# Order of the last pair of heads, place of two final norms, and seven of the last unit's V rows moved to VectorE

### Which function is being tuned?

```python
# x: (128 tokens, 1024); eid: (128, heads, 16) picked experts
g = jax.nn.softmax(fv, axis=-1)
hpre = jnp.einsum('bd,bhkd->bhk', xb, u_tab[eid])
a = jax.nn.gelu(hpre, approximate=False) * g
h = h + jnp.einsum('bhk,bhkd->bd', a, v_tab[eid])
...
y = _rmsnorm(h, p['norm_final'])
```

### What was edited?

The last pair of heads of layer 1 is taken in the order third tile, short tile, fourth tile, so that the last two units, 70 and 71, are the fourth tile with one head each. The final norms and stores of the third and the short tile move among the dots of units 70 and 71; the fourth tile alone is normed after the last V row. In unit 71 the V rows 1, 3, 5, 7, 9, 11 and 13 are added by VectorE, and TensorE takes the other nine.

```diff
@@ -80,6 +80,7 @@
 PER_LAYER = 36
 SLOTS = 2 * PER_LAYER
 DVE_ROWS = (5, 9, 15)
+LAST_ROWS = (1, 3, 5, 7, 9, 11, 13)
 SHARED = range(2, 51)
 
 
@@ -91,7 +92,7 @@
         self.packed = tile == FULL
         first = 16 * layer + 8 * group + 2 * pair
         self.heads = (first, first + 1) if self.packed else (first + i,)
-        self.dve_rows = DVE_ROWS if number in SHARED and not self.packed else ()
+        self.dve_rows = LAST_ROWS if number == SLOTS - 1 else DVE_ROWS if number in SHARED and not self.packed else ()
         self.rows = [k for k in range(TOPK) if k not in self.dve_rows]
         self.first = self.packed or i == 0
         self.last = self.packed or i == 1
@@ -102,10 +103,9 @@
     for layer in range(2):
         for group in range(2):
             for pair in range(HEADS // 2):
-                for tile in (2 * group, 2 * group + 1):
-                    out += [Slot(len(out) + i, layer, group, pair, tile, i) for i in range(2)]
-                if group:
-                    out.append(Slot(len(out), layer, group, pair, FULL, 0))
+                last = layer and pair == HEADS // 2 - 1
+                for tile in ((2, FULL, 3) if last else (2, 3, FULL)) if group else (0, 1):
+                    out += [Slot(len(out) + i, layer, group, pair, tile, i) for i in range(1 if tile == FULL else 2)]
     return out
 
 
@@ -124,7 +124,8 @@
 GATE_IN = {(3, 1): 0, (4, 1): 1, (5, 1): 2, (7, 1): 3, (8, 1): 4, (9, 1): 5}
 MIX_IN = {(3, 10): 0, (4, 10): 1, (6, 2): 2, (7, 10): 3, (8, 10): 4, (10, 1): 5}
 NORM_IN = {10: 2, 11: 3, 12: 4, 30: 5, 31: 6, 48: 7, 50: 8, 51: 9}
-FINAL_IN = {54: 0, 56: 1}
+FINAL_IN = {54: 0, 56: 1, 70: 2, 71: FULL}
+FINALS = (0, 1, 2, FULL, 3)
 
 
 def turned_before(q, half):
@@ -672,14 +673,14 @@
 
             def store(t):
                 n = P if t < FULL else LAST
-                sp.wait_ge(y_ready2, t + 1)
+                sp.wait_ge(y_ready2, FINALS.index(t) + 1)
                 sp.dma_start(io["y"][t * P:t * P + n, :], H[0:n, t, :]).then_inc(y_stored, 16)
 
             store(0)
             load_pair(14)
             store(1)
             load_pair(15)
-            for t in range(2, TILES):
+            for t in FINALS[2:]:
                 store(t)
             sp.wait_ge(y_stored, 16 * TILES)
             sp.wait_ge(win_out, 16 * 5)
@@ -1021,7 +1022,7 @@
                 dve.tensor_scalar(rt[0:n, t, 0:1], rt[0:n, t, 0:1], 1.0 / D, EPS, ALU.mult, ALU.add).then_inc(last_ms, 1)
 
             def final_scale(t, n):
-                dve.wait_ge(last_root, t + 1)
+                dve.wait_ge(last_root, FINALS.index(t) + 1)
                 rsqrt_refined(rt[0:n, t, 2:3], rt[0:n, t, 1:2], rt[0:n, t, 0:1], rt[0:n, t, 3:4])
                 dve.scalar_tensor_tensor(H[0:n, t, :], H[0:n, t, :], rt[0:n, t, 2:3], GAINF[0:n, :], ALU.mult, ALU.mult)\
                    .then_inc(y_ready2, 1)
@@ -1160,9 +1161,9 @@
                 if j in FINAL_IN:
                     if k == 5:
                         dve.wait_ge(gainf_in, 16)
-                        final_square(FINAL_IN[j], P)
+                        final_square(FINAL_IN[j], tokens(FINAL_IN[j]))
                     if k == 9:
-                        final_scale(FINAL_IN[j], P)
+                        final_scale(FINAL_IN[j], tokens(FINAL_IN[j]))
                 if j == 0:
                     first_slot(k)
 
@@ -1201,7 +1202,8 @@
                         dot(j, k)
                         between(j, k)
                 weigh(SLOTS - 1)
-                flush(SLOTS - 2)
+                for k in SLOT[-1].dve_rows:
+                    add_row(SLOTS - 1, k)
                 flush(SLOTS - 1)
 
             def route_first(j):
@@ -1227,10 +1229,8 @@
             route_first(0)
             dve.wait_ge(sinks_in, 16)
             slots()
-            for t in range(2, TILES):
-                n = P if t < FULL else LAST
-                final_square(t, n)
-                final_scale(t, n)
+            final_square(3, P)
+            final_scale(3, P)
 
         @block.scalar
         def _(act):
@@ -1581,7 +1581,7 @@
                 if k == 3 and j in NORM_IN:
                     root(NORM_IN[j])
                 if k == 7 and j in FINAL_IN:
-                    final_root(FINAL_IN[j], P)
+                    final_root(FINAL_IN[j], tokens(FINAL_IN[j]))
                 if k == 15 and j == 0:
                     root(1)
                     xt_copy(1)
@@ -1592,7 +1592,7 @@
                     attend(*step)
 
             def final_root(t, n):
-                act.wait_ge(last_ms, t + 1)
+                act.wait_ge(last_ms, FINALS.index(t) + 1)
                 act.activation(rt[0:n, t, 1:2], rt[0:n, t, 0:1], ACT.Sqrt).then_inc(last_root, 1)
 
             def slots():
@@ -1621,8 +1621,7 @@
             sigmoid_whole(1)
             act.wait_ge(fold_in, 16)
             slots()
-            for t in range(2, TILES):
-                final_root(t, P if t < FULL else LAST)
+            final_root(3, P)
 
         @block.tensor
         def _(pe):
```

### Where does the old version spend its time?

The page is one execution under the profiler, slowest core; times in us unless marked ns, Lnnn a source line. Parts: engine busy times, 40 slices in busy tenths (PEclk is TensorE's granted clock), DMA queues, the critical chain, the costliest instruction groups (busy, mean ns, idle before and its releaser), DMA issues.

```text
span 3438.4 us, 29178 instructions
## 1 busy us (share of the span) xinstructions
PE 2765.8 (80%) x7825; PEld 1310.0 (38%) x7825; DVE 2370.8 (69%) x5394; ACT 940.8 (27%) x2220; POOL 2307.6 (67%) x2331
## 2 busy tenths in 40 slices
PE   1597899967779888787787899887987878788776
PEld 1554443333335434333343445443343324333222
DVE  6836677767777776667777778767776666666663
ACT  4322222212232343212233225322222222222221
POOL 1116777767777677667777767677777677677774
PEclk9798999989889999998999999999999999999999
DMA  3348999999999999999999999999999999999997
GB/s 51 68 174 327 408 409 403 408 398 395 401 409 403 401 386 405 409 409 407 402 401 409 401 386 403 396 409 408 402 399 408 408 410 408 401 409 409 403 405 268
DMA packets 366817, 1290.96 MB, mean 375 GB/s; under 512 B 41832, under 2 KB 45544, under 8 KB 365432
## 3 DMA queue, kind: packets, MB, share of 16 engines
q0 software_dynamic: 331776, 1208.11, 89.1%
q1 hardware_dynamic: 34880, 80.99, 7.3%
HBM read 1283.21 MB, written 3.83 MB: 374 GB/s over the span
## 4 chain that ended last, share of the span: by engine, by line
DMA 33%; POOL 25%; PE 23%; issue 12%; DVE 4%; ACT 2%; SPq 1%; DVEq 0%; ACTq 0%; POOLq 0%
DMA arena<-in_peer_u,eid 16%; DMA arena<-in_peer_v,eid 15%; PE ps L1789 14%; POOL arena L2081 13%; POOL arena L2068 12%; PE ps L1718 2%; PE ps L1746 2%; DMA arena<-in_x 1%; PE ps L1894 1%; DVE arena L693 1%; DVE arena L1014 1%; PE ps L1846 1%; SPq L597 1%; DVE arena L984 1%; PE ps L1668 0%
## 5 line engine op out<-in xcount | busy, mean ns | idle before, releaser
L1789 PE MATMUL ps<-arena 128*128 128x512 f32 x4068 | 2054.9, 634 | 502.0 <-DMA arena<-in_peer_v,eid 357.0
L984 DVE CUSTOM_DVE_ANT_0 arena<-arena,ps 128x1024 f32<-128x1024 f32 x1058 | 1290.9, 1220 | 850.2 <-DMA arena<-in_peer_u,eid 834.4
L2081 POOL DMA_INDIRECT arena<-in_peer_v,eid x1152 | 1140.9, 990 | 517.5 <-issue 278.2
L2068 POOL DMA_INDIRECT arena<-in_peer_u,eid x1152 | 1139.4, 989 | 489.9 <-issue 304.0
L1789 PEld LDWEIGHTS ps<-arena 128*128 128x128 f32 x4068 | 756.1, 199 | 1535.0 <-issue 1079.4
L1366 ACT ACTIVATE arena<-ident,av 128x128 f32<-128x128 f32 x889 | 333.0, 397 | 858.5 <-PE ps L1789 766.9
L1746 PE MATMUL ps<-arena 128*128 128x256 f32 (+2 forms) x1088 | 288.2, 396 | 7.2 <-issue 2.7
L1746 PEld LDWEIGHTS ps<-arena 128*128 128x128 f32 x1088 | 204.0, 200 | 151.8 <-issue 123.2
L1006 DVE SCALAR_TENSOR_TENSOR arena<-arena,av 128x1024 f32<-128x1024 f32 x135 | 173.6, 1286 | 23.0 <-DMA arena<-in_peer_v,eid 17.4
L1337 ACT COPY arena<-ps 128x256 f32<-128x256 f32 x72 | 26.8, 373 | 495.9 <-PE ps L1774 495.9
L1718 PE MATMUL ps<-arena 128*128 128x512 f32 (+1 forms) x320 | 154.3, 603 | 0.8 <-ACT arena L566 0.8
(11 more groups left out here) (215 smaller groups left out, 1873.0 us busy)
## 6 DMA issues: line engine op xcount, KB each, us to landing
arena<-in_peer_wq SPq DMA_DIRECT2D x16, 2048.0 KB, 18.9
arena<-in_peer_u,eid POOLq DMA_INDIRECT x1152, 11.1
arena<-in_peer_v,eid POOLq DMA_INDIRECT x1152, 11.1
arena<-in_w_glu SPq DMA_DIRECT2D x2, 4096.0 KB, 13.9
arena<-in_w_q SPq DMA_DIRECT2D x2, 4096.0 KB, 32.1
arena<-in_w_o SPq DMA_DIRECT2D x2, 4096.0 KB, 26.1
arena<-in_keys SPq DMA_DIRECT2D x16, 256.0 KB, 20.8
arena<-in_x SPq DMA_DIRECT2D x10, 256.0 KB, 19.9
```

The source lines that it names most:

```text
L984: dve.tensor_tensor_reduce(UROWS[:, g % RING, :], UROWS[:, g % RING, :], x, 1.0, 0.0, ALU.mult, ALU.add, hp[:, j % 2, k:k + 1]).then_inc(d ...
L1789: mm = pe.matmul(ps[:, half, :], DIAG[:, (PE_DONE[j] + i) % 4, :], VROWS[:, g % RING, half * 512:(half + 1) * 512], start=(s.first and i = ...
L2068: pool.indirect_dma_start(UROWS[:, g % RING, :], None, io[f"peer_u{SLOT[j].layer}"], bass.IndirectOffsetOnAxis(ap=eid[:, j % 4, k:k + 1], ...
L2081: pool.indirect_dma_start(VROWS[:, g % RING, :], None, io[f"peer_v{SLOT[j].layer}"], bass.IndirectOffsetOnAxis(ap=eid[:, j % 4, k:k + 1], ...
```

### How fast was the old version?

| | us |
|---|---|
| median of 3 | 3443.28 |
| lowest, highest | 3442.04, 3449.44 |
| the profiled execution | 3440.18 |
| its span | 3438.4 |
| PE busy (share of the span) | 2765.8 (80%) |
| DVE busy | 2370.8 (69%) |
| POOL busy (issuing gathers) | 2307.6 (67%) |
| DMA, mean over the span | 375 GB/s |

### Did it help?

The kernel needs nearly the same time, 0.33% less.

| | before, us | with the change, us |
|---|---|---|
| median of six | 3444.01 | 3431.96 |
| lowest, highest | 3439.81, 3449.44 | 3425.49, 3433.6 |
| the profiled execution | 3440.18 | 3432.7 |
| its span | 3438.4 | 3430.9 |

The ratio is 0.9967, with a 95% interval of 0.9956 to 0.9978: 7.6 to 15.2 us faster.

What follows compares the result with a forecast made beforehand. Gathers were taken to bound the kernel up to the last dots, TensorE after them. Saving 7.65 + 8.1 and giving back 1.9, about 14 us less, led to 3429.5 us, between 3425 and 3435.

Steps and rivals of the forecast that it cites:

- sum of 14 us: Whole change: 7.65 us from the end plus 8.1 from the last rows and flush wait, less 1.9 for stores.
- Two norms less at the end: Behind the last product: two of three final norms leave the end, 7.65 us saved; one flush, norm and store remain.
- The wait of TensorE for the flush of its banks: After the last dot: TensorE's wait for the flush of its PSUM banks goes, 1.31 us saved.
- The stores in the stretch that the gathers bound: Among the last dots: 0.75 MB of stores of the third and short tile share the DMA, 1.9 us given back.
- The norms on VectorE hide in the idle time ahead of the dots: Last units' dots: norms of some 3.9 us each fit 1.27 us idle a dot, queued rows hiding what sticks out.
- The rival in which norms and table loads hold up the dots: Last units: 14.7 us back with stores and no row gain, against 7.65 saved, about 3450 us; slower: chance 0.02.
- The last unit's rows go at 1.28 us each: V rows after the last dot: sharing makes gathers the bound, 1.28 us a row, about 20.9 us against 27.73.

### Why the prediction came out right, and which step missed

The main cause of the gain is that two of the three final norms, with their stores, left the end of the kernel. From the last flush to the end of the span the kernel took 16.1 us before and 8.3 with the change. With the norms and stores put back at the end, and the rest of the change kept, it was 15.8, and the kernel took 3437.2 us against 3432.0 with the whole change and 3442.3 for the kernel before beside it. Net of what they cost among the dots, the norms and stores are worth 5.6 to 5.7 us of the 9.9 that the traces show; the seven V rows on VectorE add 3.3 to 3.4, and the order of the tiles alone 0.9.

The forecast of 3429.5 us, between 3425 and 3435, held the measured 3432.0; its sum of 14 us was too large against the 9.9 us that the traces show from the last unit ahead of the change to the end. That the time came out only 2.5 us from the forecast is in part luck: 9.9 us off the median of 3443.3 from which the forecast was made give 3433.4, and the range was wide enough to hide a miss of 4 us in the sum. Point by point:

- Two norms less at the end, 7.65 us: right, 7.8 measured.
- The wait of TensorE for the flush of its banks, 1.3 us: right in the last rows, where the changed order alone saves 1.6 us. But the same order lengthens the dots of the last three units from 121.0 to 122.0 us, which the prediction did not foresee. That is one gap of 3.4 us between two dots in place of 2.5, in which a packet of the profile's instruction queue is moved; in the kernel before, this packet comes when the last dot has already started. That the packet is the cause is not shown. On its own the order moved nothing that could be timed (ratio 1.0002, 0.9991 to 1.0013).
- The stores in the stretch that the gathers bound, 1.9 us: right, 1.7 measured. With the stores alone moved back to the end, the dots took 122.0 us instead of 123.7.
- The norms on VectorE hide in the idle time ahead of the dots: right. With them among the dots but without the stores, the three units took 122.01 us; without either 122.02 and 121.99. The rival in which norms and table loads hold up the dots did not come about.
- The last unit's rows go at 1.28 us each once TensorE and VectorE share them, 6.8 us saved: this is the step that missed. They saved 3.2 to 3.4 us (last gelu to flush 29.6 us with all rows on TensorE, 26.4 and 26.1 with seven on VectorE). The rate of 1.28 us comes from 409 GB/s, which the DMA has while gathers queue up: among the dots one takes 12 to 13 us from issue to landing, nine to ten times 1.28. Over the first rows of the last unit it moved 255 GB/s, since few were on their way: rows up to 5 go out 2.5 us apart, each behind a product of the unit before; row 6 waits for the product of row 0, and 5.3 to 5.6 us pass from the issue of a gather to the use of its row. With six buffers more for the last unit, the gathers from row 6 on went out at the pace of GpSimd, the DMA rose to 416 GB/s, and the stretch fell from 26.4 to 24.0 us in the one trace taken of it (the medians do not show it). So up to 2.4 of the missing 3.4 us are the wait for V buffers; against traces in which TensorE's clock also stayed at 1.00 it is 1.4 to 2.2. The slow start of rows 0 to 5 was not changed in any run.

The Trainium skill, "DMA: Bandwidth & Descriptors", section "Anatomy of one DMA", puts a fixed part of about 2 us on every transfer, whatever its size, on top of the bytes at 436 GB/s; for 512 KB an estimate by that page is 3.2 us. The trace agrees that a row takes far longer than its bytes at 409 GB/s (1.28 us), but shows 5.3 to 5.6 us from issue to use, and that measurement decides: a ring that is refilled only when a row is used pays that time, however fast the DMA is.

A second loss lies in TensorE's clock. With the change TensorE idles between the rows, and after 4 us in which it was busy for 2.5, the granted clock left 1.00 (2.4 GHz) for its lower level (1.2 GHz) over a part of the next two stretches of 4 us, whose means are 0.74 and 0.83. The Trainium skill, "TensorE: Matmul & The Clock Gate", Part 1, says that activity releases the throttle and idleness brings it back. The trace agrees in so far as the clock fell after TensorE had idled; but with the norms and stores back at the end TensorE idled as much between the rows (busy 2.36 and 2.06 us in two stretches of 4 us, one after the other), and the clock stayed at 1.00. The cost is small: with idle matmuls that kept the clock at 1.00 the rows took 1.1 us less, and in that other trace, in which it stayed at 1.00 unaided, 0.2 us less.

### What carries over to other kernels?

Work that stands alone behind the last transfer is worth its whole length when it can be put where its engine idles, and it costs there only what it takes of the bounding resource, here 1.7 us of stores against 7.8. A second engine for the last rows makes them faster only as far as rows can arrive: count the buffers and the time from issue to use, not the peak rate of the DMA, because a queue that kept the DMA full is gone at the end. Where executions differ by more than the effect does, count the stretches of each trace from the last point that no edit touches.

### What did the runs show of the hardware that was not expected?

With at most the six rows of the V ring on their way, the DMA moved 179 to 278 GB/s in the four stretches of 4 us from 3392 us on, against 409 with both rings in use. The issue of a gather on GpSimd, which takes 0.94 us nearly everywhere, took 1.90 us once in the last rows with the change, and 1.90 or 1.91 us again in the traces with idle matmuls, with the norms and stores at the end and with the late stores, each time for row 7, the first that a row of VectorE had released; with six buffers more it did not. The reason was not tried.

In all eight traces, those of the two kernels and of six variants, the queue named `q14 instruction` moves four packets in the last three units. The first and, where it falls among the dots, the last lie in a gap of 3.4 to 3.5 us between two dots, 2.56 being the rule; the two between them go with no gap. The changed order moved the last packet into the stretch that the gathers bound, and that goes with about 1 us there. What the packets carry was not looked into.
